# The last attention layer's output projection, in one full-precision pass and in three fp32r passes

**Trace summary.** One profiled execution on the slowest core, in us unless ns is written; L12 is line 12 of the kernel. 1 busy time (PEld: TensorE's weight loads), 2 busy tenths in 40 slices (PEclk: granted clock), 3 DMA queues, 4 the chain that ended last, 5 costly groups with the idle time before them and its releaser, 6 DMA issues.

```text
span 1951.5 us, 41366 instructions
## 1 busy us (share of the span) xinstructions
PE 1908.1 (98%) x17188; PEld 1236.2 (63%) x17188; DVE 866.2 (44%) x1575; ACT 544.2 (28%) x959; POOL 117.2 (6%) x136
## 2 busy tenths in 40 slices
PE   7999999999999999999988999999999999999998
PEld 6896789858888888888865344443535353444435
DVE  6677786887676887666665020201011020202012
ACT  1421356554444666544552100000000000000000
POOL 0000000000000000000200202010010102020100
PEclk9999999999999999999999999999999999999999
DMA  9678744335563506666225999999999999999994
GB/s 305 211 281 304 259 173 164 126 128 196 173 200 110 165 27 212 194 194 187 91 79 194 385 422 407 422 409 422 411 419 422 409 421 408 423 403 423 403 420 182
DMA packets 184326, 545.75 MB, mean 280 GB/s; under 512 B 32060, under 2 KB 86877, under 8 KB 159197
## 3 DMA queue, kind: packets, MB, share of 16 engines
q1 hardware_dynamic: 172205, 526.11, 70.6%
q0 software_dynamic: 7616, 12.63, 2.3%
q10 hardware_dynamic: 4336, 4.51, 0.7%
HBM read 535.83 MB, written 9.46 MB: 279 GB/s over the span
## 4 chain that ended last, share of the span: by engine, by line
PE 91%; DVE 5%; ACT 1%; DMA 1%; issue 1%; SPq 0%; DVEq 0%; ACTq 0%
PE bank L1684 21%; PE sum L1701 15%; PE sum L1684 8%; PE bank L1287 7%; PE sum L1269 7%; PE bank L760 5%; PE bank L1289 4%; PE sum L824 2%; PE bank L925 2%; PE bank L778 1%; PE sum L1362 1%; PE sum L804 1%; PE sum L805 1%; PE sum L806 1%; DMA ring<-in_w_out 1%
## 5 line engine op out<-in xcount | busy, mean ns | idle before, releaser
L1684 PE MATMUL bank<-ring,hg 128*32 128x512 f32 x2688 | 293.4, 595 | 0.7 <-issue 0.7
L1287 PE MATMUL bank<-hT_hl,w_hi 128*128 128x512 f32 x608 | 216.3, 399 | 2.0 <-DVE hT_hl L2500 1.3
L1684 PEld LDWEIGHTS bank<-ring,hg 128*32 128x32 f32 x2688 | 89.9, 110 | 196.0 <-issue 195.0
L2523 DVE TENSOR_TENSOR w_lo<-ring,w_hi 128x1024 fp32r<-128x1024 f32 x130 | 156.1, 1223 | 77.0 <-ACT w_hi L2074 76.0
L1684 PE MATMUL sum<-x_odd,hg 128*32 128x384 f32 x2048 | 189.0, 486 | 0.0
L2074 ACT ACTIVATE w_hi<-ring 128x1024 fp32r<-128x1024 f32 x130 | 136.8, 1059 | 124.9 <-PE sum L1269 66.3
L1289 PE MATMUL bank<-hT_hl,w_lo 128*128 128x256 f32 x608 | 170.7, 281 | 0.0
L3323 DVE TENSOR_TENSOR gated<-gated,bank 128x512 f32<-128x512 f32 (+1 forms) x32 | 21.0, 655 | 303.9 <-PE bank L1684 223.8
L2337 ACT ACTIVATE ey<-sum,gate_of 128x256 f32<-128x256 f32 x24 | 11.4, 473 | 501.1 <-PE sum L1701 496.7
L3314 DVE COPY gate_of<-row_table 128x3 f32<-128x3 f32 x8 | 1.4, 170 | 333.2 <-DMA xrows<-ey,targeti 333.2
L1701 PE MATMUL sum<-ring,actT 128*32 128x256 f32 x2688 | 146.5, 379 | 0.0
(11 more groups left out here) (649 smaller groups left out, 2987.3 us busy)
## 6 DMA issues: line engine op xcount, KB each, us to landing
ring<-in_sw_we_gate SPq DMA_DIRECT2D x56, 1024.0 KB, 13.4
ring<-in_sw_we_up SPq DMA_DIRECT2D x56, 1024.0 KB, 14.8
ring<-in_sw_we_down SPq DMA_DIRECT2D x56, 1024.0 KB, 14.6
x_odd<-in_sw_we_gate SPq DMA_DIRECT2D x64, 768.0 KB, 14.9
x_odd<-in_sw_we_up SPq DMA_DIRECT2D x64, 768.0 KB, 15.0
x_odd<-in_sw_we_down SPq DMA_DIRECT2D x64, 768.0 KB, 14.1
ring<-in_w_in SPq DMA_DIRECT2D x36, 1024.0 KB, 7.7
ring<-in_w_ff SPq DMA_DIRECT2D x32, 1024.0 KB, 5.4
```

What stands on the lines that cost most here:

```text
L1287: mm(o[:, :].rearrange("p (a n) -> p a n", a=2), hi[:, k, cols], hT_hl[:, :, kk, :], start=(kk == 0), stop=False)
L1684: last = mm(wide_banks[half][x][32 * q:32 * q + 32, 0:n], hg[:, k, 32 * x:32 * x + 32], w[:, n * q:n * (q + 1)], start=(k == 0), stop=(k = ...
L2523: v.tensor_tensor(w_lo[:, hp % SPLITS, :], ring[:, W.place(key), lo:lo + PIECE // 2], w_hi[:, hp % SPLITS, :].bitcast(F32), ALU.subtract). ...
```

**Timings so far.**

| what | value |
|---|---|
| time, median of 3 runs (lowest to highest) | 1948.81 us (1947.15 to 1951.6) |
| the profiled execution's own time | 1953.24 us |
| its span in the profile | 1951.5 us |
| PE busy | 1908.1 us (98%) |
| DVE busy | 866.2 us (44%) |
| ACT busy | 544.2 us (28%) |
| busy from 990 to 1000 us: PE, DVE, ACT | 6.96, 8.98, 5.11 us |
| busy from 1000 to 1010 us: PE, DVE, ACT | 8.27, 9.01, 8.57 us |
| busy from 1020 to 1030 us: PE, DVE, ACT | 10.00, 3.53, 4.12 us |
| granted clock of PE from 950 to 1060 us | 1.00 |

**Computes.**

```python
def swa_mixer(h, w_in, q_g, k_g, sinks, memq_g, w_out, mem_k, mem_v):
    ...
    o = jnp.einsum('bnhgqc,bnchd->bnqhgd', p.astype(vv.dtype), vv).reshape(b, s, SWA_Q_WIDTH)
    m = memory_attention(q_mem, memq_g, mem_k, mem_v)
    return jnp.concatenate([o, m], axis=-1) @ w_out

            hn = rms_norm_3(h, sw_attn_norm_g[j])
            h = h + swa_mixer(hn, sw_w_in[j], sw_q_norm_g[j], sw_k_norm_g[j], sw_sinks[j],
                              sw_memq_norm_g[j], sw_w_out[j], mem_k, mem_v)
            hn = rms_norm_3(h, sw_ffn_norm_g[j])
            h = h + moe_swiglu(hn, sw_router[j], sw_we_gate[j], sw_we_up[j], sw_we_down[j])
```

**Modification.** Each piece of the projection's weights is split in two: ScalarE rounds it to an upper half in fp32r (`so_high`, in SBUF that other tensors have left), and VectorE subtracts to get the lower half in place (behind `SO_LOW`). The heads' outputs are split in the same way by VectorE at the eviction, in two operations instead of one copy. TensorE then does three fp32r matmuls for each product (upper by upper, upper by lower, lower by upper) in place of one of full float32. ScalarE does its halves at four of its steps of the loop over pairs, VectorE at four of its own.

```diff
+SO_HIGH = {2: 0, 4: 1, 6: 2, 8: 3}
+SO_LOW = {3: 0, 5: 1, 7: 2, 9: 3}
...
+        so_hi = {0: nrm_r[:, :, :].rearrange("p a b -> p (a b)"), 1: dT_hi[:, :, :].rearrange("p a b -> p (a b)")}
+        so_hi[2], so_hi[3] = so_hi[0], so_hi[1]
...
             def sw_out(k):
-                for i in (2 * k, 2 * k + 1):
-                    pe.wait_ge(*J.emptied("aO", i))
-                sum_rows("so", "sw_out", 4, mix3, ks=(k,))
+                lo = ring_r[:, W.place(("sw_out", k)), :].rearrange("p (k n) -> p k n", k=2)
+                for t in range(NT):
+                    for h in range(2):
+                        for j in range(2):
+                            if t + h == 0:
+                                pe.wait_ge(*J.emptied("aO", 2 * k + j))
+                                pe.wait_ge(*c.at("rows_low", "so", k, j))
+                            m_hi, m_lo = (x[2 * k + j][:, t * P:(t + 1) * P] for x in (swm_hi, swm_lo))
+                            hi, cs = so_hi[k][:, j * D + h * 512:j * D + (h + 1) * 512], slice(h * 512, (h + 1) * 512)
+                            mm(acc[2 * t + h][:, :], m_hi, hi, start=(k + j == 0), stop=False)
+                            mm(acc[2 * t + h][:, :], m_hi, lo[:, j, cs], start=False, stop=False)
+                            last = mm(acc[2 * t + h][:, :], m_lo, hi, start=False, stop=(k == 3 and j == 1))
...
+            def so_high(k):
+
+                act.wait_ge(*W.ready(("sw_out", k)))
+                act.wait_ge(*(c.at("sw_values") if k < 2 else c.at("piece_used", "so", k - 2)))
+                for j in range(2):
+                    go(f(so_hi[k][:, j * D:(j + 1) * D], ring[:, W.place(("sw_out", k)), j * D:(j + 1) * D], ACT.Copy), c.sig("rows_high", "so", k, j))
+
             for i in range(SW_PAIRS + SM_PAIRS + 2):
...
                 if i >= SW_PAIRS:
                     turned_probs(i - 2)
+                if i in SO_HIGH:
+                    so_high(SO_HIGH[i])
...
                 if i >= 3:
                     dve.wait_ge(*c.at("quarter_done0", "aO", i - 3))
-                    do(v.tensor_copy(mix3[:, i - 3, :], bank("aO", i - 3)[:, 0:S]), J.free("aO", i - 3))
+                    b = bank("aO", i - 3)
+                    do(v.tensor_copy(swm_hi[i - 3], b[:, 0:S]))
+                    do(v.tensor_tensor(swm_lo[i - 3], b[:, 0:S], swm_hi[i - 3].bitcast(F32), ALU.subtract), J.free("aO", i - 3))
+                if i in SO_LOW:
+                    k = SO_LOW[i]
+                    for j in range(2):
+                        dve.wait_ge(*c.at("rows_high", "so", k, j))
+                        cs = slice(j * D, (j + 1) * D)
+                        v.tensor_tensor(ring_r[:, W.place(("sw_out", k)), cs], ring[:, W.place(("sw_out", k)), cs], so_hi[k][:, cs].bitcast(F32), ALU.subtract)\
+                            .then_inc(c.sig("rows_low", "so", k, j).sem, 1)
```

More of the change, by code:

```diff
@@ L375, in program @@
             mix1_hi = mix3_low = sp_("mix1_hi", 8, S)
-            sp_("unit_14", 1024, dt=F32)
+            unit_14 = sp_("unit_14", 4, S)
             unit_15 = sp_("unit_15", 4, S)
@@ L488, in program @@
         mix3 = U(13, 8, S)
+        so_hi = {0: nrm_r[:, :, :].rearrange("p a b -> p (a b)"), 1: dT_hi[:, :, :].rearrange("p a b -> p (a b)")}
+        so_hi[2], so_hi[3] = so_hi[0], so_hi[1]
+        swm_hi = [mix3_low[:, k, :] for k in range(4)] + [unit_14[:, k, :] for k in range(4)]
+        swm_lo = [mix3_low[:, 4 + k, :] for k in range(4)] + [probT_r[:, k // 2, k % 2 * S:(k % 2 + 1) * S] for k in range(4)]
         diag = U(12, DIAGS, P)
@@ L1583, in sw_out @@
             def sw_out(k):
-                for i in (2 * k, 2 * k + 1):
-                    pe.wait_ge(*J.emptied("aO", i))
-                sum_rows("so", "sw_out", 4, mix3, ks=(k,))
+                lo = ring_r[:, W.place(("sw_out", k)), :].rearrange("p (k n) -> p k n", k=2)
[10 more added lines that the diff above has]
+                            last = mm(acc[2 * t + h][:, :], m_lo, hi, start=False, stop=(k == 3 and j == 1))
+                        if k == 3 and t + h < 2:
+                            last.then_inc(c.sig("sums", "so", 2 * t + h).sem, 1)
+                s = c.sig("piece_used", "so", k)
+                last.then_inc(s.sem, 1)
+                free([("sw_out", k)], s)
             pair_scores(0)
```

**Outcome.** About level: a run takes 0.48% more time than it did.

| what | before | changed |
|---|---|---|
| time, median of 5 runs (lowest to highest) | 1950.92 us (1947.15 to 1953.0) | 1958.37 us (1957.09 to 1960.15) |
| ratio, 95% interval | 1 | 1.0048 (1.0037 to 1.0059) |
| the profiled execution's time, span | 1953.24, 1951.5 us | 1959.57, 1957.9 us |
| PE, DVE, ACT busy | 1908.1, 866.2, 544.2 us | 1909.1, 878.6, 552.2 us |
| mean granted clock of PE, profiled execution | 0.993 | 0.990 |

The change costs 0.48%, some 9.4 us. The two medians in the table are 7.45 us apart (0.38%), near the lower end of the interval; in 24 later runs the kernel before took 1948.70 us, 9.67 us less than the changed one. All five timed runs of the changed kernel have a mean clock of 0.989 or 0.990.

The account below looks back on a forecast made before the run. The prediction took TensorE, waiting on VectorE's program order in the last attention layer, as the bound: 11.4 us of delays less 6.2 us saved is 5.2 us, a little coming back, so 1948.8 + 5.0 = 1953.8 us, range 1949.5 to 1957.5 us.

Parts of the forecast that it names:

- the saving: In the projection, 24 fp32r matmuls replace eight full-precision ones: 7.03 to 5.5 us a piece, 6.2 us saved over four.
- the delays: In the last attention layer, lower halves right behind evictions delay TensorE's next work by 2.9, 2.3, 2.9 and 3.3 us: 11.4 us.
- 1.22 us for a subtraction: On VectorE, each lower half was to take 1.22 us, two per piece, so 2.45 us.
- the delay reached the end about one for one: Behind the last attention layer the experts keep TensorE busy, so a later start is a later end, about one for one.
- ScalarE's upper halves: In the projection's weights, the upper halves were expected to fall in ScalarE's idle time; no size given.
- the spacing: In the projection, fp32r matmuls of 512 columns were estimated to start 0.23 us apart, making 5.5 us a piece.
- the prediction's sum: Over the last attention layer's projection: 11.4 us of delays less 6.2 us saved, a loss of 5.2 us carried to the end.
- The forecast's other side: In the projection, lower halves hidden behind TensorE's work, only the saving stands: 1942.6 us; faster by over 0.2% had chance 0.08.
- the evictions, grown from one operation to two: On VectorE, a second eviction of about 0.44 us per pair of heads, near the present 0.42 us.

**Why the prediction had the direction and not the size.**

**The main cause.** The change is 9.4 us slower because VectorE's subtractions, which make the lower halves of the projection's weights, stand in its program behind the evictions of the heads' outputs, where TensorE waits for what VectorE does next. Of the 9.4 us, 4.3 us are matmuls at a lower clock behind these waits, and the rest is what the waits themselves cost beyond the saving. Without the eight subtractions the kernel took 1945.26 us, 0.2% less than the kernel before (1948.70 us); with three of the four pairs of them moved ahead of the eviction's wait, nothing left out, it took 1947.26 us, level with before (ratio 0.9984 to 1.0002). The Trainium skill, "TensorE: Matmul & The Clock Gate", in the table at its top, states that VectorE's queue is a strict first in, first out; the trace agrees: VectorE sat idle for 8.59 us ahead of the eviction of the seventh pair of heads and did the 2.36 us of subtractions behind it.

**Right: the delays.** The prediction put the four delays, one for each of the four pieces of the projection's weights, at 2.9, 2.3, 2.9 and 3.3 us, 11.4 us in all. From the starts in the two traces they are 3.1 us (to the start of the first piece), 2.2 us (from its end to the maxima of the seventh pair), 2.7 us (from the end of the second piece to the turn, the transposes, of the eighth pair) and 2.7 us (from the outputs of the last two pairs to the matmuls that need the final eviction), 10.7 us in all. Also right: 1.22 us for a subtraction was close (2.36 us for two), and the delay reached the end about one for one, 9.66 us at the first round of the experts and 9.4 us in the time. ScalarE's upper halves did no harm that shows at the end: TensorE waited for ScalarE's copies once, 0.85 us, but without the lower halves the first piece starts only 0.8 us later than before, which the second operations of the two evictions ahead of it, 0.46 us each, account for.

**Mis-sized a little: the saving.** It was put at 1.5 us a piece and 6.2 us in all, though the spacing that it was worked out from, 24 steps of 0.233 us, makes 1.4 us a piece and 5.7 us in all. A piece of the projection took 6.96 us from its start to what follows, and 5.77 us at the full clock in the changed kernel, so 1.2 us. The last piece gave more back, 1.7 us, since its first three matmuls run while the rest still wait: from the first of the rest to what follows it took 5.40 us with the clock kept at full, and the whole piece 7.06 us before. That is some 5.4 us for the four. With the clock kept at full by extra matmuls in TensorE's waits, the net loss was 5.1 us by the timed ratio (1.0026), beside 5.2 us in the prediction's sum. So close an agreement is luck: the delays were put 0.7 us too high and the saving 0.8 us.

**Wrong: the clock.** The step that failed is that the sum, four delays less the saving of four pieces, had only matmuls at the full clock, as all rows of this stretch before show. The delays made TensorE wait for 2.65, 2.98, 3.31 and 2.5 us (the last in two parts, 1.58 and 0.91 us), and behind each the granted clock fell from 2.4 to 1.2 GHz. On TensorE's path this made the scores of the eighth pair 3.17 us in place of 2.00 us, and the third piece 7.24 us in place of 5.77 us. The traces of the changed kernel and of the one with filled waits drift apart by 1.2, 1.6 and 1.5 us at the second, third and fourth piece, in all 4.3 us; by the timed ratios (1.0048 and 1.0026) it is 4.3 us as well. This term was missing, and it is nearly the same in size as the whole forecast loss. The mean clock shows it outside the one profile: 0.989 or 0.990 in all five runs of the changed kernel, 0.993 or 0.994 in the eight with the waits filled. The trace before did show the lower level on either side of the stretch, from 940 to 943 us and from 1066 to 1076 us. The Trainium skill, "TensorE: Matmul & The Clock Gate", Part 1, states that TensorE runs at half its clock unless recent activity has released it; the rows agree, with starts 0.43 us apart at one level and 0.23 us at the other.

**The forecast's other side.** The prediction named the way in which the change gains: lower halves hidden in VectorE's idle time, at 1942.6 us. Moving three of the four pairs there brought it to 1947.26 us. Even with no subtraction at all the gain is 3.9 us and not 6.2 us. The smaller saving (some 5.4 us) and the evictions, grown from one operation to two (0.8 us at the first piece), account for most of that.

**Still open.** What decides whether the clock falls is not settled, and the length of a wait alone does not decide it. In the kernel with the subtractions moved, the wait of 2.46 us that stayed has no low stretch behind it in the one profile taken, but the clock was low from 992 to 995 us, behind a wait of 1.97 us; before the change it stayed at full behind the same wait of 1.97 us. Each profile also has a low stretch ahead of the places that the change moves: from 940 to 943 us before, behind a wait of 2.29 us, from 935 to 937 us with the subtractions moved, and from 983 or 984 to 987 us in the other three. In the changed kernel the one from 984 us follows no wait of TensorE that its timeline shows in the 40 us ahead of it, and the wait of 2.29 us, also there, has no low stretch behind it.

**What to carry to other kernels.**

Before adding work to an engine with idle time, look at what it does right after the place in its program: here 2.36 us of work ahead of a wait of 3 to 9 us cost nothing that shows, and the same work behind the wait was on the path. When a sum lengthens TensorE's waits, as here to between 2.5 and 3.3 us, give it a term for the matmuls behind them at 1.2 GHz, with a chance of its own as not every such wait brings the low clock, and read it afterwards from the granted clock of each stretch. Filling such waits with matmuls into a free bank is a cheap way to measure that term.

**What the hardware showed that was not expected.**

TensorE's granted clock fell behind four waits of 2.5 to 3.31 us, in a stretch in which it stayed at full before the change with waits of up to 1.97 us, and extra matmuls of 2.33 to 2.43 us a group in the waits kept it up: a kernel that does more work on TensorE was 4.3 us faster. The same wait did not always have the same effect: behind 2.29 us the clock was low before the change and full after it, and behind 1.97 us full before and low with the subtractions moved.
